# Spatial mix weights turned by blocked loads and VectorE instead of TensorE

**Profiler page.** The page is one execution under the profiler, slowest core; times in us unless marked ns, Lnnn a source line. Parts: engine busy times, 40 slices in busy tenths (PEclk is TensorE's granted clock), DMA queues, the critical chain, the costliest instruction groups (busy, mean ns, idle before and its releaser), DMA issues.

```text
span 1541.3 us, 29779 instructions
## 1 busy us (share of the span) xinstructions
PE 1526.5 (99%) x12343; PEld 1368.3 (89%) x12343; DVE 1045.9 (68%) x1750; ACT 577.6 (37%) x1038; POOL 360.1 (23%) x333
## 2 busy tenths in 40 slices
PE   9999999999999999999999999998999999999998
PEld 9999999999998899899898898887888988888887
DVE  6656565775867678676887678777615787787346
ACT  5323222353354244434445455472112256541121
POOL 0000000020422124032342124334430043343510
PEclk9999999999999999999999999999999999999999
DMA  5322322323333334323334143554234334562331
GB/s 171 110 83 84 104 88 83 110 82 103 98 115 91 103 102 119 111 84 101 94 112 148 60 136 96 164 159 128 84 108 137 98 114 148 148 169 82 121 125 55
DMA packets 151859, 170.75 MB, mean 111 GB/s; under 512 B 6348, under 2 KB 122480, under 8 KB 151728
## 3 DMA queue, kind: packets, MB, share of 16 engines
q1 hardware_dynamic: 119728, 138.71, 29.4%
q10 hardware_dynamic: 31920, 29.97, 6.6%
q0 software_dynamic: 80, 0.20, 0.0%
HBM read 151.82 MB, written 17.04 MB: 110 GB/s over the span
## 4 chain that ended last, share of the span: by engine, by line
PE 48%; DMA 2%; DVE 1%; issue 0%; ACTq 0%; ACT 0%
PE acc L415 13%; PE acc L417 13%; PE acc L416 13%; PE aux L417 1%; PE aux L416 1%; PE aux L415 1%; PE aux L1420 1%; DMA p_turn<-sqs 1%; DMA pt_second<-p_turn 1%; PE aux L1463 1%; DMA p_turn<-xns 1%; PE aux L1438 1%; PE aux L1439 0%; PE aux L1386 0%; PE aux L643 0%; PE aux L645 0%
## 5 line engine op out<-in xcount | busy, mean ns | idle before, releaser
L415 PE MATMUL acc<-xhis,whi 128*128 128x264 f32 (+2 forms) x1848 | 609.0, 330 | 0.0
L417 PE MATMUL acc<-xhis,wlo 128*128 128x264 f32 (+2 forms) x1848 | 601.9, 326 | 0.0
L416 PE MATMUL acc<-xlos,whi 128*128 128x264 f32 (+2 forms) x1848 | 601.8, 326 | 0.0
L415 PEld LDWEIGHTS acc<-xhis,whi 128*128 128x128 f32 x1848 | 348.1, 188 | 29.5 <-issue 0.6
L417 PEld LDWEIGHTS acc<-xhis,wlo 128*128 128x128 f32 x1848 | 347.9, 188 | 29.2
L416 PEld LDWEIGHTS acc<-xlos,whi 128*128 128x128 f32 x1848 | 348.2, 188 | 27.1
L410 POOL TENSOR_TENSOR wlo<-raw,whi 128x1024 fp32r<-128x1024 f32 x84 | 206.7, 2462 | 371.9 <-DVE whi L2612 371.9
L406 ACT ACTIVATE whi<-raw 128x1024 fp32r<-128x1024 f32 x158 | 164.0, 1048 | 131.5 <-PE acc L417 119.3
L410 DVE TENSOR_TENSOR wlo<-raw,whi 128x1024 fp32r<-128x1024 f32 x81 | 99.8, 1235 | 36.9 <-ACT whi L406 36.7
L2290 DVE TENSOR_TENSOR wlo<-raw,whi 128x1024 fp32r<-128x1024 f32 x77 | 95.0, 1236 | 27.3 <-ACT whi L406 27.1
L2612 DVE CAST whi<-raw 128x1024 fp32r<-128x1024 f32 x84 | 61.4, 733 | 54.0 <-PE acc L417 53.8
(11 more groups left out here) (394 smaller groups left out, 2781.1 us busy)
## 6 DMA issues: line engine op xcount, KB each, us to landing
raw<-in_w_in SPq DMA_DIRECT2D x38, 1024.0 KB, 5.6
raw<-in_hgrn_w_in SPq DMA_DIRECT2D x32, 1024.0 KB, 5.9
raw<-in_pool_w_in SPq DMA_DIRECT2D x15, 1024.0 KB, 5.6
raw<-in_pool_w_out SPq DMA_DIRECT2D x8, 1024.0 KB, 5.0
raw<-in_hgrn_w_out SPq DMA_DIRECT2D x8, 1024.0 KB, 5.1
raw<-in_w_out SPq DMA_DIRECT2D x8, 1024.0 KB, 5.0
v_turn<-vb ACTq DMA_DIRECT2D x8, 544.0 KB, 2.7
raw<-in_pool_w_grp SPq DMA_DIRECT2D x4, 1024.0 KB, 5.1
```

What stands on the lines that cost most here:

```text
L415: pe.matmul(dst, stat[0], mov[0], start=first, stop=False)
L416: pe.matmul(dst, stat[0], mov[1], start=False, stop=False)
L417: return pe.matmul(dst, stat[1], mov[0], start=False, stop=last)
```

**Starting point.**

| what | value |
|---|---|
| median of three runs | 1543.41 us |
| lowest and highest run | 1538.64 and 1545.29 us |
| span of the profiled execution | 1541.3 us |
| TensorE matmul busy | 1526.5 us, 99% of the span |
| TensorE weight loads busy | 1368.3 us, 89% |
| VectorE busy | 1045.9 us, 68% |
| ScalarE busy | 577.6 us, 37% |
| GpSimd busy | 360.1 us, 23% |
| mean granted TensorE clock | 0.998 |

**Reference program.**

```python
def chunked_spatial_gating(u, v, ln_g, ln_b, w_s, b_s):
    vn = layer_norm(v, ln_g, ln_b).reshape(B, nc, CHUNK_2, GMLP_GROUPS, GMLP_GROUP_DIM)
    causal = jnp.tril(jnp.ones((CHUNK_2, CHUNK_2), dtype=bool))
    w = jnp.where(causal[None], w_s, jnp.zeros_like(w_s))
    mixed = jnp.einsum('gts,bcsgd->bctgd', w, vn) + b_s.T[None, None, :, :, None]
    return u * mixed.reshape(B, S, GMLP_WIDTH)

for l in range(DEPTH):                      # DEPTH = 2
    h = jnp.einsum('bsd,de->bse', x, w_in[l]) + b_in[l]
    q, k, v, z_a, u_g, v_g, z_g, g_a, g_g = split_columns(h)
    y_a = sliding_window_attention(q, k, v, attn_sinks[l]) * silu(z_a)
    y_g = chunked_spatial_gating(gelu(u_g), gelu(v_g), ..., w_spatial[l], b_spatial[l]) * silu(z_g)
    ...
```

**Modification.** Per layer, one load of `ws` becomes four. Each brings one column of blocks of 32x32 so that the order of the blocks is already the turned one; VectorE's transpose then turns each block of 32x32 by itself, in the k unit, and the product with the mask follows in the v unit. The four transposes on TensorE and the read of PSUM go away. The counts of the semaphore of the layer's small loads rise from 6 to 9 transfers.

```diff
-                            side += [("vtc", 0), ("ws", 0)]
+                            side.append(("vtc", 0))
...
-                elif what == "ws":
-                    pe.wait_ge(lc_landed, 96 * i + 96)
-                    for g in range(4):
-                        mm = pe.transpose(aux2[:, 1, P * g:P * g + P], ws[:, g, :], ident[:, :])
-                    mm.then_inc(ws_full, 1)
...
-                rows(ws[:, :, :], a["w_spatial_2"].rearrange("l g t s -> t (l g) s")[:, 4 * i:4 * i + 4, :])
+                by_blocks = a["w_spatial_2"].rearrange("l g (b y) (a x) -> a y (l g b) x", b=4, a=4)
+                for b in range(4):
+                    rows(ws[32 * b:32 * b + 32, :, :].rearrange("p g (b x) -> p (g b) x", b=4),
+                         by_blocks[b, :, 16 * i:16 * i + 16, :])
...
-                            dve.wait_ge(lc_landed, 96 * i + 96)
+                            dve.wait_ge(lc_landed, 16 * 9 * (i + 1))
...
                     elif stage in ("k", "v"):
+                        if stage == "k":
+                            dve.wait_ge(c_landed, 32)
+                            dve.wait_ge(lc_landed, 16 * 9 * (i + 1))
+                            dve.transpose(wst[:, :, :].rearrange("p g t -> p (g t)"),
+                                          ws[:, :, :].rearrange("p g t -> p (g t)")).then_inc(ws_turned, 1)
                         if stage == "v":
                             k_low(i)
+                            dve.wait_ge(ws_turned, i + 1)
+                            dve.tensor_tensor(wst[:, :, :], wst[:, :, :], causal[:, None, :].to_broadcast([P, 4, P]),
+                                              ALU.mult).then_inc(ws_ready, 1)
                         for c in range(2):
                             residual(i, 2 * (stage == "v") + c)
...
-                        elif what == "ws":
-                            dve.wait_ge(c_landed, 32)
-                            dve.wait_ge(ws_full, i + 1)
-                            dve.tensor_tensor(wst[:, :, :], aux2[:, 1, :].rearrange("p (g t) -> p g t", g=4),
-                                              causal[:, None, :].to_broadcast([P, 4, P]), ALU.mult)\
-                               .then_inc(ws_ready, 1)
```

More of the change, by code:

```diff
@@ L349, in program @@
         zb_ready, zbhi_ready, zblo_ready = sem("zb_ready"), sem("zbhi_ready"), sem("zblo_ready")
-        lc_landed, ws_full, ws_ready = sem("lc_landed"), sem("ws_full"), sem("ws_ready")
+        lc_landed, ws_turned, ws_ready = sem("lc_landed"), sem("ws_turned"), sem("ws_ready")
         sigc_ready = sem("sigc_ready")
```

**Predicted.** TensorE was taken to bound the kernel where the change acts. Minus 0.9 us for the transposes plus 0 to 0.6 us of stalls was nothing against the runs' spread: 1543.0 us, 8 in 10 between 1538.5 and 1548.5.

**Effect.** About level: a run takes 0.37% more time than it did.

The changed kernel took 1548.55 us (median of 7 runs, 1543.27 to 1552.54), the kernel before beside it 1540.56 us (7 runs, 1538.64 to 1545.29). The ratio is 1.0037 with a 95% interval of 1.0024 to 1.0051: slower by a third of a per cent, and clearly so. The ratio is an estimate from the fast runs of both kernels; the quotient of the two medians would be 1.0052. The profiled execution spans 1547.0 us, that of before 1541.3 us.

A forecast was written before the change was run, and what follows sets the result against it.

The forecast's parts named there:

- TensorE gains about 0.9 us; that is the whole gain on the path.: On TensorE's gapless stream around the change, four transposes fewer per layer save about 0.9 us over two layers.
- VectorE is 1.44 us later, and 1.48 us of slack just hold it.: Before a weight split, masked product (0.68 us) and block transpose (0.76 us) delay VectorE; stall 0 to 0.3 us per layer.
- Three more issues of about 0.45 us; the loads arrive in time.: Small loads in 128-byte pieces: needed some 21 us after issue, where landing took 4.6 to 6.8 us.
- Behind it VectorE has idle time, so the delay is not carried on.: After the weight split, VectorE's idle time absorbs its delay of about 1.44 us.
- The strongest way to slower: Small pieces land some 6 us late, splits slip, TensorE stalls 4 to 5 us per layer: about 1552 us.

**Why the prediction was wrong.**

The forecast was 1543.0 us (1538.5 to 1548.5), no difference outside the spread of the runs; measured were 1548.55 us, slower by 0.37% (0.24 to 0.51).

**The main cause.** Taking eight transposes off TensorE made a wait elsewhere. The attention probabilities are stored to memory to be turned and loaded back from ScalarE's queue. With 16 TensorE instructions fewer (8 weight loads, 8 products) a fetch of TensorE's instructions, a packet of 16,384 bytes, came about 2 us later against the work and, in the second layer, fell into the issue of the last four of those loads; one issue then took 0.8 to 1.1 us longer, the last load was issued about when a 1 MB weight load was, and it landed late. With the transposes taken out alone, and nothing added anywhere, the kernel took 1546.68 us against 1542.02 for the kernel before (ratio 1.0026, 1.0010 to 1.0042); with all eight of them run in the first layer, so that as many instructions lay ahead, it took 1542.10 against 1543.18 (0.9997, 0.9987 to 1.0007). Nine profiles (of eight kernels, the changed one twice) agree: where the packet started 7.4 to 7.6 us after ScalarE's last eviction (copy out of PSUM) ahead of the store, the four loads were issued in 1.8 us, the last of them landed in 2.7 to 3.2 us, and TensorE waited 0 to 0.9 us; where it started 9.5 to 9.7 us after, they were issued in 2.6 to 3.0 us, the weight load was issued ahead of the last of them or within 0.1 us behind it, that one landed in 5.5 to 6.2 us, and TensorE waited 3.7 to 5.1 us. In the changed kernel the granted clock was then 0.84 instead of 1.00 for 11 us, and 28 products took 3.25 us instead of 1.75.

The Trainium skill, page "Runtime: NRT & Kernel Launch", section "Instruction fetch mechanics", says that each engine's instructions are refilled in 16 KiB blocks of 256 instructions over a DMA queue of its own, and calls the cost of crossing a block mostly hidden. The trace agrees on the size; on the cost it differs here: in the five profiles where the fetch met the issue of another queue's loads, TensorE waited 3.7 to 5.1 us for those loads.

**Step by step.**

- "TensorE gains about 0.9 us; that is the whole gain on the path." The first layer's half of the gain is about there: the changed kernel was 0.68 us behind the kernel before when that layer's small loads began (903.61 against 902.93) and 0.30 us behind at its last eviction before the last store of probabilities (1044.49 against 1044.19). The step that failed is the word whole: it took the removal to be a pure saving and gave the loads of the probabilities no term in the sum. In the second layer a wait that had been 0 became 4.97 us, about 80 us behind the place of the second layer's transposes.
- "VectorE is 1.44 us later, and 1.48 us of slack just hold it." The split is the rounding of a weight piece to a high part and the subtraction to a low part, which TensorE's products need. The size was right, 1.40 us, and by itself it holds: with VectorE's work but the old single load, TensorE waited for no weight split. (That kernel still took 1548.59 us, for the main cause above.)
- "Three more issues of about 0.45 us; the loads arrive in time." The loads did arrive in time. What was mis-sized is the issuing: three issues at 0.45 us would have put the queue back by 1.4 us; in the second layer the four issues took 2.65 us and the next one 2.78 instead of 0.81, so ScalarE evicted the first q unit 2.9 us late and VectorE ran late from there. TensorE waited 2.0 us for split weights: 0.9 us ahead of any new VectorE work, by the lateness alone, and 1.1 us where the lateness and the 1.40 us together overran the slack. With the blocked loads alone only the 0.9 us were there and the kernel was no slower (1.0007, 0.9989 to 1.0024). With everything the change adds but the transposes kept it was 2.0 us and 1.0018 (1.0003 to 1.0032). So this is, as far as these two kernels tell, the second, smaller part of the loss.
- "Behind it VectorE has idle time, so the delay is not carried on." Nothing contradicts it: much later, the last store of probabilities is issued 0.19 to 0.25 us after the same eviction in all nine profiles.
- The strongest way to slower, late landing of the small pieces, did not happen: they landed within 5.9 us.

The two parts add up to about what was measured: 0.26% for the transposes taken out and 0.18% for the rest make 0.44%, against 0.37% and, in a second set of runs, 0.57%. Both intervals are wide (0.10 to 0.42% and 0.03 to 0.32%), so the sum fits but proves little.

What stays open:

- That the fetch holds up the issue follows from the two meeting in every profile with the late fetch and hardly in the other four (in one of them the packet reached 0.13 us into the first issue), and from the kernel that restored only the count. In the first layer such a packet fell into the issue of an earlier group of these loads in all nine profiles, and one issue took 1.22 to 1.72 us each time. But a long issue alone does not point to a fetch: in the kernel before, four issues of other loads from this queue took 1.15 to 1.27 us with no such packet beside them. What inside the DMA engines or the queue makes an issue wait no trace here shows.
- That the weight load makes the last load land late follows from its place in both layers of the nine profiles: issued 0.6 to 1.3 us behind the last load, that load landed in 2.7 to 3.2 us; issued ahead of it or within 0.1 us behind it, in 5.5 to 6.4 us. No kernel moved the weight load alone.
- The wait for the probabilities in the first layer, 2.0 to 4.8 us in all profiles, goes with the weight load's place as well, and no fetch took part there. It was 4.0 us before, with the weight load 0.04 us behind the last load; in the two profiles of the changed kernel it was 2.0 us, with the weight load 0.37 us behind, and 4.7 us, with it 0.36 us ahead. So that wait differs between executions of one kernel.
- Each profile is of one execution, and the runs of a kernel spread: with the transposes taken out alone from 1541.73 to 1550.14 us, the profiled one 1549.38. The long wait need not be in every execution.

**What to carry to other kernels.**

In a kernel whose engines are tuned to within a microsecond of each other, a change of a few instructions on the longest stream also moves its instruction fetches against everything else; look where they fall before a small gain or loss is put down to the work that was moved. A saving on the bounding engine is certain only up to the next place where it waits for a transfer, and there a microsecond can decide which of two transfers goes first. And when loads are split, price the queue that issues them and the engine that stands behind it, not the landing alone.

**What the runs showed of the hardware.**

- One instruction packet of 16,384 bytes took 0.93 to 1.37 us at that place in the nine profiles. In the five profiles with the late fetch the issue of a load from ScalarE's queue that met it took 1.23 to 1.57 us instead of 0.47 to 0.48.
- Issued 0.6 to 1.3 us ahead of a 1 MB load on another queue, a load of 128 KB landed in 2.7 to 3.2 us (four cases); issued up to 0.9 us behind it or within 0.1 us ahead, in 5.5 to 6.4 us (eleven cases).
- Leaving out 16 TensorE instructions moved that packet by 9.53 - 7.59 = 1.94 us; eight pairs at the 0.23 us at which such pairs follow each other in the stream make an estimate of 1.8 us. It is no rule: the packet ahead of it moved by 7.8 us (from 16.3 to 8.5 us ahead of the same eviction).
- Splitting a load of 256 KB in pieces of 512 bytes into four with pieces of 128 bytes left each landing no longer (3.1 to 5.9 us against 4.6 to 6.8) but lengthened the issue of the load behind it, from 0.54 to 0.98 us in the first layer and from 0.81 to 2.78 us in the second. With four loads in pieces of 512 bytes that next issue took 0.45 us in the second layer, and two issues later in the queue 1.67 and 1.59 us.
- VectorE's transpose of 128x512 in blocks of 32x32 took 0.71 us, no more than two of 128x256 (0.76 us).
